# Output projection and first value chunks by seven half-size products per pair of chunks, with 8 MB of expert weights loaded later

## What was changed

A pair of chunks, cut into 2 by 2 blocks (rows by inner dimension on the left, inner dimension by chunk on the right), is multiplied in seven products of 128 rows, 512 inner elements and 256 columns, where the plain form has eight. The products work on sums and differences of blocks. This is done for `out0` with `out1`, `out2` with `out3`, and `kv4` with `kv5`; partial results are collected in `h` and `vm` by VectorE, with some products accumulated in the same bank. VectorE makes the sums for the output projection, GpSimd those for the value chunks. The chunks `out1` to `out3` get places of their own and are read with `out0`. The 8 MB of units 1, 3 (first half) and 5 (second half) are issued after `wq1`, when the additions of the last output products are done; before, 4 MB were issued after `out3`'s transfer and 4 MB after `wq0`'s. The transposes for the next norm follow the last output product.

```diff
+        PRODUCTS = ("x11w11", "x12w21", "s3t3", "s2t2", "s1t1", "x22t4", "s4w22")
+        SECOND = ("x12w21", "s3t3", "x22t4")
 ...
-        chunk("kv4")
-        chunk("kv5")
+        for step, bank in (("x11w11", 6), ("x12w21", 7), ("s3t3", 0), ("s2t2", 6), ("s1t1", 7), ("x22t4", 0), ("s4w22", 6)):
+            place(f"values_{step}", bank)
+        where["kv4"] = where["kv5"] = where["values_s4w22"]
         for i in range(NT):
             place(f"ynT{i}", 2 + i)
-        for n in range(4):
-            chunk(f"out{n}")
+        for step in PRODUCTS:
+            for m in range(2):
+                place(f"out{m}_{step}", 2 + m if step in SECOND else (1, 4)[m])
+        for m in range(2):
+            for c in range(2):
+                where[f"out{2 * m + c}"] = where[f"out{m}_s4w22"]
 ...
+        apart = {f"out{m}": cut(at, SLOT) for m, at in ((1, QD0), (2, BT0), (3, BK0))}
+        for m, at in enumerate((XT0, XT0 + 3 * SLOT, PQ0, AR0)):
+            apart[f"wo{m}"] = cut(at, SLOT)
+        RINGED = [label for label in ORDER if label not in apart]
 ...
+        OPERANDS = ["s3", "t3_0", "s1", "t3_1", "s2", "s4", "t1_0", "t2_0", "t1_1", "t2_1", "t4_0", "t4_1"]
 ...
-                if n > PRE and ORDER[n] not in apart:
-                    product(sp, ORDER[n - PRE])
+                if ORDER[n] in ("out1", "out2", "out3"):
+                    continue
+                if ORDER[n] not in apart and RINGED.index(ORDER[n]) > PRE:
+                    product(sp, RINGED[RINGED.index(ORDER[n]) - PRE])
 ...
+                if ORDER[n] == "out0":
+                    product(sp, "sc21")
+                    for q in range(2):
+                        taken(sp, f"Y1{q}")
+                    for label in ("out1", "out2", "out3"):
+                        lw_, lp = PRE_CHUNKS[label]
+                        sp.dma_start(apart[label], a[lw_][lp]).then_inc(sem("late_out_landed"), 16)
 ...
-                if ORDER[n] in ("out3", "wq0"):
-                    if ORDER[n] == "out3":
-                        sp.wait_ge(sem("mixers_through"), 1)
-                        sp.wait_ge(sem("yT_ready"), NT)
-                        load(*early.pop(0))
-                    else:
-                        load(*early.pop(0))
-                        load(*early.pop(0))
-            assert not early
+                if ORDER[n] == "wq1":
+                    product(sp, "out3")
+                    for q in range(2):
+                        taken(sp, f"out{2 * q + 1}")
+                    load(1)
+                    load(3, 0)
+                    load(5, 1)
 ...
+            s1, s2, s3, s4 = mem_sums
+            t3, t2 = value_sums
+            lo, hi = slice(0, NP), slice(NP, KC)
+            wa, wb = (home(ORDER.index(f"kv{4 + c}")).rearrange("p (k n) -> p k n", k=KC) for c in range(2))
+            pool.wait_ge(sem("memT_ready"), 1)
+            operand("s3", s3, memT[:, lo, 0:P], memT[:, lo, P:T], ALU.subtract)
+            operand("s1", s1, memT[:, lo, P:T], memT[:, hi, P:T], ALU.add)
+            operand("s2", s2, s1, memT[:, lo, 0:P], ALU.subtract)
+            operand("s4", s4, memT[:, hi, 0:P], s2, ALU.subtract)
+            chunk_landed(pool, "kv4")
+            chunk_landed(pool, "kv5")
+            operand("t3", t3, wb[:, hi], wb[:, lo], ALU.subtract)
+            operand("t1", wb[:, lo], wb[:, lo], wa[:, lo], ALU.subtract)
+            operand("t2", t2, wb[:, hi], wb[:, lo], ALU.subtract)
+            product(pool, "values_x12w21")
+            operand("t4", wa[:, hi], wa[:, hi], t2, ALU.subtract)
 ...
-            natural("kv4", memT)
+            def value_product(step):
+
+                o = begin(pe, f"values_{step}")
+                wa, wb = weights("kv4"), weights("kv5")
+                s1, s2, s3, s4 = mem_sums
+                t3, t2 = value_sums
+                lo, hi = slice(0, NP), slice(NP, KC)
+                left, right, needs = {"x11w11": (memT[:, lo, 0:P], wa[:, lo], None), "x12w21": (memT[:, hi, 0:P], wa[:, hi], None),
+                                      "s3t3": (s3, t3, "t3"), "s2t2": (s2, t2, "t2"), "s1t1": (s1, wb[:, lo], "t1"),
+                                      "x22t4": (memT[:, hi, P:T], wa[:, hi], "t4"), "s4w22": (s4, wb[:, hi], "s4")}[step]
+                if needs is not None:
+                    pe.wait_ge(sem("mem_operands_ready"), 1 + MEM_OPERANDS.index(needs))
+                opens = step in ("x11w11", "x12w21", "s3t3", "s1t1")
+                for k in range(NP):
+                    ins = t.matmul(o[:, 0:WCOL], left[:, k, :], right[:, k, :], start=(opens and k == 0), stop=(k == NP - 1),
+                                   skip_group_check=True)
+                done(ins, f"values_{step}")
+
+            for step in ("x11w11", "x12w21", "s3t3", "s2t2"):
+                value_product(step)
             pe.wait_ge(sem("odn_ready"), 1)
             for i in range(NT):
                 turn4(f"odT{i}", [odn[:, i, m * P:(m + 1) * P] for m in range(4)])
             for i in range(NT):
                 pe.wait_ge(sem("yn_ready"), i + 1)
                 turn4(f"ynT{i}", [Yn[:, i, m * P:(m + 1) * P] for m in range(4)])
-            natural("kv5", memT)
-            t.sem_inc(sem("mixers_through"), 1)
+            for step in ("s1t1", "x22t4", "s4w22"):
+                value_product(step)
+            t.sem_inc(sem("stage_through"), 1)
             for i in range(NT):
                 taken(pe, f"odT{i}")
-            for m in range(4):
-                natural(f"out{m}", xT, lambda i: pe.wait_ge(sem("yT_ready"), i + 1))
-                if m == 2:
-                    pe.wait_ge(sem("h_cols_ready"), 2)
-                    turn_half("h1", 0, h)
+            def pair_product(m, step):
+
+                o = begin(pe, f"out{m}_{step}")
+                wa, wb = weights(f"out{2 * m}"), weights(f"out{2 * m + 1}")
+                s1, s2, s3, s4 = left_sums
+                t3, t2 = right_sums[m]
+                lo, hi = slice(0, NP), slice(NP, KC)
+                left, right = {"x11w11": (xT[:, lo, 0:P], wa[:, lo]), "x12w21": (xT[:, hi, 0:P], wa[:, hi]), "s3t3": (s3, t3), "s2t2": (s2, t2),
+                               "s1t1": (s1, wb[:, lo]), "x22t4": (xT[:, hi, P:T], wa[:, hi]), "s4w22": (s4, wb[:, hi])}[step]
+                opens = step in ("x11w11", "x12w21", "s3t3")
+                for k in range(NP):
+                    ins = t.matmul(o[:, 0:WCOL], left[:, k, :], right[:, k, :], start=(opens and k == 0), stop=(k == NP - 1), skip_group_check=True)
+                done(ins, f"out{m}_{step}")
+
+            for step in PRODUCTS:
+                for m in range(2):
+                    if step == "x11w11":
+                        pe.wait_ge(sem("yT_ready"), 1)
+                    elif step == "x22t4":
+                        pe.wait_ge(sem("operands_ready"), 1 + OPERANDS.index(f"t4_{m}"))
+                    elif step in ("s3t3", "s2t2", "s1t1"):
+                        pe.wait_ge(sem("operands_ready"), 1 + OPERANDS.index(f"{step[2:]}_{m}"))
+                    elif step == "s4w22":
+                        pe.wait_ge(sem("operands_ready"), 1 + OPERANDS.index("s4"))
+                    pair_product(m, step)
+            pe.wait_ge(sem("h_cols_ready"), 2)
+            turn_half("h1", 0, h)
             natural("kv6", memT)
 ...
+            o, o2 = product(dve, "values_x11w11"), product(dve, "values_x12w21")
+            link(v.tensor_copy(vm[:, 0, 0:WCOL], o[:, 0:WCOL]))
+            dve.sem_inc(drained[where["values_x11w11"][0]], 1)
+            dlink(v.tensor_tensor(vm[:, 0, 0:WCOL], o2[:, 0:WCOL], vm[:, 0, 0:WCOL], ALU.add), "values_x12w21")
 ...
+            taken(dve, "values_s2t2")
+            o = product(dve, "values_s3t3")
+            dlink(v.tensor_tensor(vm[:, 1, WCOL:2 * WCOL], o[:, 0:WCOL], vm[:, 1, 0:WCOL], ALU.add), "values_s3t3")
 ...
-            def residual(w, s, dst, g):
-
-
-                for m in range(4):
-                    o = two(product(dve, f"{w}{m}"))
-                    hv = h[:, :, m * WCOL:(m + 1) * WCOL]
-                    dlink(v.tensor_tensor(hv, o, hv, ALU.add), f"{w}{m}")
-                    dve.sem_inc(sem("h_cols_ready"), 1)
-                    if m == 2:
-                        take_half(s, 0, dst, g)
-                dve.sem_inc(sem("h_ready"), 1)
-                take_half(s, 1, dst, g)
-
+            s1, s2, s3, s4 = left_sums
+            lo, hi = slice(0, NP), slice(NP, KC)
+            chunks_of = [[home(ORDER.index(f"out{2 * m + c}")).rearrange("p (k n) -> p k n", k=KC) for c in range(2)] for m in range(2)]
+
+            def operand(name, dst, in0, in1, op):
+
+                assert OPERANDS[operands[0]] == name
+                operands[0] += 1
+                v.tensor_tensor(dst, in0, in1, op).then_inc(sem("operands_ready"), 1)
+                dve.wait_ge(sem("operands_ready"), operands[0])
+
+            operands = [0]
+
+            def right(name, m):
+
+                wa, wb = chunks_of[m]
```

(117 more changed lines are left out.)

## What the kernel has to compute

```python
h = h + jnp.concatenate([y_rwkv, y_diff], axis=-1) @ w_out[i]
...
memn = rms_norm(mem, mem_norm_g[i])
kv = memn @ wkv                 # 256 x 2048; the last 1024 columns are the values
km, vm = jnp.split(kv, 2, axis=-1)
...
h = h + cross_attn(...)
h = h + moe(rms_norm(h, norm3_g[i]), ...)     # 32 experts, top 4
```

## Where the time went without the edit

| what | value |
|---|---|
| median of 3 runs | 1226.22 us (1225.53 to 1226.65) |
| profiled execution, its time | 1225.38 us |
| its span | 1223.6 us |
| TensorE (PE) busy | 1187.4 us, 97% |
| VectorE (DVE) busy | 313.9 us, 26% |
| ScalarE (ACT) busy | 193.6 us, 16% |
| GpSimd (POOL) busy | 14.3 us, 1%, all of it near the start |
| chain that ended last | PE 89%, DMA 4%, DVE 3%, ACT 2% |
| 1 MB chunk of `w_in`, issue to landing (median) | 5.3 us |
| granted clock of TensorE | 0.999 |

### Profiler output for the unedited kernel

One profiled execution on the slowest core, in us unless ns is written; L12 is line 12 of the kernel. 1 busy time (PEld: TensorE's weight loads), 2 busy tenths in 40 slices (PEclk: granted clock), 3 DMA queues, 4 the chain that ended last, 5 costly groups with the idle time before them and its releaser, 6 DMA issues.

```text
span 1223.6 us, 17548 instructions
## 1 busy us (share of the span) xinstructions
PE 1187.4 (97%) x7456; PEld 563.8 (46%) x7456; DVE 313.9 (26%) x775; ACT 193.6 (16%) x371; POOL 14.3 (1%) x58
## 2 busy tenths in 40 slices
PE   8999999999999999999999999999999999999997
PEld 7888878888533333333333333333333333333333
DVE  4784263221422112111121112111211111112112
ACT  1322241121211111111111111111111111111101
POOL 4000000000000000000000000000000000000000
PEclk9999999999999999999999999999999999999999
DMA  9543315829899999999999999999999999999995
GB/s 329 215 128 99 106 59 217 344 104 384 333 405 422 408 428 432 437 432 430 428 433 436 432 431 428 433 435 433 430 430 432 436 432 430 431 430 437 425 426 224
DMA packets 32797, 445.44 MB, mean 364 GB/s; under 512 B 8752, under 2 KB 9136, under 8 KB 11888
## 3 DMA queue, kind: packets, MB, share of 16 engines
q1 hardware_dynamic: 27824, 443.75, 86.6%
q10 hardware_dynamic: 4928, 1.05, 0.4%
HBM read 443.47 MB, written 1.31 MB: 363 GB/s over the span
## 4 chain that ended last, share of the span: by engine, by line
PE 89%; DMA 4%; DVE 3%; ACT 2%; another core or an unknown queue 1%; issue 1%; DVEq 0%; SPq 0%; ACTq 0%
PE ps L1589 34%; PE ps L1631 17%; PE ps L1022 9%; PE ps L1043 7%; PE ps L1551 5%; PE ps L1533 4%; DMA arena<-in_moe_w 4%; PE ps L1517 2%; PE ps L1539 2%; ACT arena L968 1%; PE ps L1544 1%; PE ps L1057 1%; PE ps L1083 1%; PE ps L1440 1%
## 5 line engine op out<-in xcount | busy, mean ns | idle before, releaser
L1589 PE MATMUL ps<-ring,arena 128*64 128x512 f32 x1056 | 230.7, 593 | 7.4 <-DMA ring<-in_moe_w 6.6
L1589 PE MATMUL ps<-arena 128*64 128x512 f32 x984 | 215.0, 593 | 8.3 <-DMA arena<-in_moe_w 8.3
L1589 PEld LDWEIGHTS ps<-ring,arena 128*64 128x64 f32 x1056 | 75.4, 137 | 159.3 <-issue 147.7
L1589 PEld LDWEIGHTS ps<-arena 128*64 128x64 f32 x984 | 70.2, 137 | 150.3 <-issue 137.6
L960 ACT ACTIVATE arena<-ps 128x512 f32<-128x512 f32 x31 | 18.5, 597 | 671.4 <-DVE ps L2218 671.4
L2218 DVE TENSOR_SCALAR ps<-ps 128x512 f32<-128x512 f32 x31 | 21.7, 699 | 389.0 <-PE ps L1589 389.0
L1631 PE MATMUL ps<-arena 128*64 128x512 f32 x512 | 113.6, 595 | 0.4 <-DMA arena<-in_moe_w 0.4
L1631 PE MATMUL ps<-ring,arena 128*64 128x512 f32 x480 | 106.3, 595 | 0.0
L1022 PE MATMUL ps<-arena,ring 128*128 128x256 f32 x448 | 98.9, 380 | 0.3 <-DVE arena L1798 0.3
L1022 PEld LDWEIGHTS ps<-arena,ring 128*128 128x128 f32 x448 | 84.5, 190 | 12.8 <-issue 1.4
L2231 DVE COPY arena<-ps 128x512 f32<-128x512 f32 x32 | 22.1, 692 | 234.7 <-PE ps L1631 234.7
(11 more groups left out here) (317 smaller groups left out, 861.8 us busy)
## 6 DMA issues: line engine op xcount, KB each, us to landing
ring<-in_moe_w SPq DMA_DIRECT2D x39, 4096.0 KB, 37.0
arena<-in_moe_w SPq DMA_DIRECT2D x36, 4096.0 KB, 41.7
arena<-in_moe_w SPq DMA_DIRECT2D x15, 2048.0 KB, 15.9
ring<-in_moe_w SPq DMA_DIRECT2D x12, 2048.0 KB, 27.5
arena<-in_moe_w SPq DMA_DIRECT2D x17, 1024.0 KB, 10.6
ring<-in_w_in SPq DMA_DIRECT2D x12, 1024.0 KB, 5.3
ring<-in_moe_w SPq DMA_DIRECT2D x10, 1024.0 KB, 7.9
ring<-in_wkv_x SPq DMA_DIRECT2D x8, 1024.0 KB, 4.8
```

The costliest lines, as they stand in the source:

```text
L1589: ins = t.matmul(ps[c * BLK:(c + 1) * BLK, 4 + b, :], xeT[:, col:col + BLK], w(k % 4)[:, f0:f0 + 512], start=False, stop=(k == KC - 1), sk ...
```

## Forecast, written ahead of the run

TensorE was taken to bound the stretch: 5.2 us of products saved, 2.4 left after VectorE's sums, about 1.9 lost waiting for the third query chunk, net -0.5. Forecast 1225.5 us, range 1222.8 to 1227.5.

## On the chip

Run time went up by 0.83%.

The changed kernel takes 1236.07 us (median of 6 runs, 1234.45 to 1238.67) against 1226.24 us before: the ratio is 1.0083, with a 95% interval of 1.0072 to 1.0093. It is slower by about 10 us, where 1225.5 us was forecast. The six executions fall into two groups, 1234.5 to 1234.8 us at a mean granted clock of 0.996 to 0.997 and 1237.3 to 1238.7 us at 0.992 to 0.995; the median lies between them, so a difference taken from it is good to about 1.5 us, and the profiled execution (1237.48) belongs to the longer group.

The account below looks back on a forecast made before the run.

Parts of the forecast that it names:

- GpSimd's sums should fit before they are needed: Value chunks: GpSimd's sums were expected to be ready in time; no size given, as no row had their price.
- The wait for the third query chunk: Query chunks: the third, queued behind the 8 MB, lands at 246.3 us, TensorE wants it at 244.3 and waits about 1.9.
- VectorE's time: Output products: VectorE's sums and additions take 19.5 us from about 194.5 to the eighth addition; TensorE's last product about 222.
- The loss of 2.8 us that was forecast: Output and value chunks: VectorE takes back half of the 5.2 us saved, so TensorE's last product comes 2.4 us earlier.
- The forecast's two terms: Last product 2.4 us earlier, then about 1.9 us of waiting at the third query chunk; given as net -0.5.
- Later transfers follow TensorE's progress, so the shift passes through unchanged: After the query chunks: later transfers move with TensorE, so the net -0.5 us reaches the kernel's end.

## Afterwards

### Why the prediction was wrong

The main cause is the work given to GpSimd. **Three subtractions of 128x1024, 2.4 us each, stopped VectorE in the middle of a chain of 0.17 us operations that TensorE depends on.** With the value chunks plain again, and so without GpSimd's sums and VectorE's additions for them, the kernel took 1227.72 us against 1236.07. With three such subtractions alone put into a kernel that doesn't use them, it took 1231.82 us against 1223.04. The second cause is the 8 MB in front of a query chunk: issued behind the fourth query chunk, they left 1231.04 us against 1236.07, in a trace without any wait for a query chunk. With both undone the kernel took 1223.04 us, 0.24% less than before the change, so the two account for the loss: 8.35 and 5.03 us, of 13.0 between 1236.07 and 1223.04. The 8.35 us hold about 2 us by which the output products ran longer with VectorE's additions for the value chunks among their own.

Point by point:

- **"GpSimd's sums should fit before they are needed" was the step that failed.** They were in time: no product waited for GpSimd. I asked only when the results would be ready and not what the instructions keep from running meanwhile. GpSimd was busy for 7.2 us just where VectorE normalises the attention's output. That normalisation took 0.2 us per operation before and was stopped for 2.0 us three times. The mixers' last gate product began at 200.1 us in place of 193.4, and the first output product at 202.4 in place of 196.5. The Trainium skill ("SBUF — State Buffer", section "Who interferes with whom") has the rule: a VectorE instruction with two inputs in SBUF contends with a GpSimd instruction that reads SBUF, over a pair of ports that it calls an exclusive lock. The trace agrees: operations with two SBUF inputs lasted 2.2 to 2.3 us until the subtraction ended. The Trainium skill says there, too, that a VectorE instruction with at most one SBUF input doesn't contend, outside some faster modes that use both ports. The trace agrees for additions with one input in a PSUM bank, which kept 0.4 us each beside GpSimd's fourth subtraction of that size; but a TENSOR_SCALAR of a single SBUF tensor was held until that subtraction ended, 0.57 us in place of 0.17, and others of 0.28 us took up to 1.36 beside GpSimd's earlier sums. Whether they ran in such a mode no run shows.
- **A second price was missing: the slow clock that can follow a pause.** After such pauses TensorE's granted clock stood at or near 0.50, that is 1.2 GHz, for some 4 us. In the kernel with the unread subtractions a pause of 4.75 us was followed by a chunk of 10.0 us in place of 6.9. There the clock added about two thirds of the pause's own length (3.1 to 4.75 us). It isn't certain: with the value chunks plain again, a pause of 3.7 us was followed by the full clock.
- **The wait for the third query chunk was forecast, at 1.9 us; it was 3.7 us, and 5.6 us with its consequence.** I counted 9.4 MB from the start of the 8 MB. The second query chunk was issued only 2.2 us ahead of them and was still moving, so the queue had 10.5 MB to carry, and it took 28.1 us from that issue (227.03) to the landing (255.15). In the profiled execution another 2.0 us went to the low clock behind the wait. The Trainium skill ("DMA: Bandwidth & Descriptors", section "Queues, rings and completion order") says that each DMA engine consumes a ring's descriptors in order; the chunk's 18.3 us from issue to landing agree, with its megabyte behind what was left of the nine before it.
- **VectorE's time was forecast rightly.** Its sums were priced at 1.22 us per 1024 columns and took 1.22 to 1.23; from its first sum to TensorE's last output product the forecast had 27.5 us (194.5 to 222) and the run 27.5 (201.2 to 228.7). The loss of 2.8 us that was forecast (2.4 us left of 5.2 saved) was for all of VectorE's work together. The sums for the output projection alone don't make TensorE wait: without the value chunks' additions in VectorE's stream the output products ran in 24.2 us, the bare time of their records. With them it was about 2 us more.
- **The forecast's two terms, 2.4 us saved on the products and 1.9 us lost at the third query chunk, add up to 0.5 us saved, so to 1225.7 us and not 1225.5.** The slip is small beside the miss of 10 us.
- **"Later transfers follow TensorE's progress, so the shift passes through unchanged" held.** The 3.4 us of products that the output projection saves came out as 3.0 us at the end of the kernel, though the DMA engines are busy through all of the experts. The 10.7 us that were lost until the experts began came out too.

Without GpSimd's part the miss would have been small: the kernel with plain value chunks, where the late 8 MB and VectorE's sums for the output projection remain, took 1227.72 us, 2.2 above the forecast 1225.5, and 1.7 us of that are the value products that it no longer saves.

### What to carry to other kernels

Before work is given to an engine that stands idle, look at which instructions of the other engines run at that moment and what they share with it: here GpSimd subtractions with SBUF inputs stopped VectorE operations with two SBUF inputs, and TENSOR_SCALARs from SBUF with one, and a chain of tiny dependent operations is hit worst, since each one can run into the next GpSimd instruction. A bulk prefetch belongs behind the small transfers that will soon be waited for in the same queue; here, issued 16.6 us later, it made the kernel 5 us faster. And a pause of TensorE is to be priced with the slow clock that may follow it.

### What the runs showed of the hardware that was not expected

- GpSimd subtractions that follow each other closely let one short VectorE operation pass between them and then block the next: 2.29, 0.17, 2.21, 0.17, 2.20 us in a row, for operations of 0.17 us.
- A `tensor_tensor` of 128x1024 in float32 from SBUF to SBUF took 2.4 us on GpSimd and 1.2 us on VectorE.
- The granted clock fell to 0.50 after a 3.7 us pause in the changed kernel, and stayed at 1.00 after a 3.7 us pause with plain value chunks. It also fell at the mixers' end after pauses of 2.6 and 2.1 us, and at the start of the experts, where no wait was longer than 1.2 us. What decides it these runs don't show.
